# Weaving two chunks of a split projection, and reordering the tail of an experts' stage

**Trace summary.** The page is one execution under the profiler, slowest core; times in us unless marked ns, Lnnn a source line. Parts: engine busy times, 40 slices in busy tenths (PEclk is TensorE's granted clock), DMA queues, the critical chain, the costliest instruction groups (busy, mean ns, idle before and its releaser), DMA issues. The chain is left out here.

```text
span 1625.7 us, 37265 instructions
## 1 busy us (share of the span) xinstructions
PE 1517.8 (93%) x15431; PEld 1231.6 (76%) x15431; DVE 935.3 (58%) x1113; ACT 768.4 (47%) x973; POOL 117.6 (7%) x66
## 2 busy tenths in 40 slices
PE   7998899999999999999999999889999898999996
PEld 6996777899999899998887888865555564555552
DVE  3496433367664568655201425576786676777774
ACT  4446226244433567431113225235676575766673
POOL 0321400002341000002100000000000000000000
PEclk9999999999999999999999999999999999999998
DMA  8657348545555445542032224349998999999992
GB/s 265 182 181 231 115 142 259 181 141 172 183 183 185 150 140 171 156 156 79 29 104 64 92 78 137 135 178 350 408 407 339 389 377 407 408 408 370 408 385 115
DMA packets 197468, 360.11 MB, mean 222 GB/s; under 512 B 12237, under 2 KB 140730, under 8 KB 197178
## 3 DMA queue, kind: packets, MB, share of 16 engines
q1 hardware_dynamic: 197306, 357.82, 61.8%
HBM read 355.03 MB, written 1.05 MB: 219 GB/s over the span
## 5 line engine op out<-in xcount | busy, mean ns | idle before, releaser
L350 PE MATMUL psum<-proj_r 128*128 128x256 f32 x1456 | 364.5, 289 | 14.6 <-DVE proj_r L335 7.8
L351 PE MATMUL psum<-proj_r 128*128 128x256 f32 x1456 | 361.6, 287 | 0.0
L319 DVE TENSOR_TENSOR ring_r<-ring,proj_r 128x2048 fp32r<-128x2048 f32 x94 | 226.4, 2409 | 162.5 <-ACT proj_r L314 161.7
L350 PEld LDWEIGHTS psum<-proj_r 128*128 128x128 f32 x1456 | 285.6, 196 | 18.2 <-issue 9.0
L2315 DVE COPY ring<-proj 128x2048 f32 x189 | 226.8, 1223 | 116.6 <-PE psum L3020 68.5
L351 PEld LDWEIGHTS psum<-proj_r 128*128 128x128 f32 x1456 | 285.6, 196 | 0.1
L314 ACT ACTIVATE proj_r<-ring 128x2048 fp32r<-128x2048 f32 x93 | 177.5, 1909 | 108.0 <-PE psum L354 107.6
L1733 ACT ACTIVATE ring<-proj 128x1024 f32 x188 | 191.3, 1051 | 11.0 <-issue 8.2
L354 PE MATMUL psum<-proj_r,ring_r 128*128 128x256 f32 x1456 | 190.1, 284 | 2.6 <-DVE ring_r L319 2.6
L354 PEld LDWEIGHTS psum<-proj_r,ring_r 128*128 128x128 f32 x1456 | 181.6, 192 | 3.0 <-DVE ring_r L319 2.8
L440 PE MATMUL psum<-u,ring 128*128 128x256 f32 x512 | 123.6, 387 | 6.1 <-ACT proj L1566 6.1
(11 more groups left out here) (527 smaller groups left out, 2308.4 us busy)
## 6 DMA issues: line engine op xcount, KB each, us to landing
ring<-in_w_in SPq DMA_DIRECT2D x65, 1024.0 KB, 5.3
proj<-in_w_exp_gate SPq DMA_DIRECT2D x128, 512.0 KB, 7.6
proj<-in_w_exp_up SPq DMA_DIRECT2D x128, 512.0 KB, 9.7
proj<-in_w_exp_down SPq DMA_DIRECT2D x128, 512.0 KB, 8.4
ring<-in_w_ada SPq DMA_DIRECT2D x24, 1024.0 KB, 7.8
ring<-in_w_ffn_in SPq DMA_DIRECT2D x22, 1024.0 KB, 5.1
ring<-in_w_ffn_out SPq DMA_DIRECT2D x11, 1024.0 KB, 4.9
ring<-in_w_out SPq DMA_DIRECT2D x8, 1024.0 KB, 5.0
```

The source lines that it names most:

```text
L319: dve.tensor_tensor(ring_r[:, at.slot, :], ring[:, at.slot, :], self.heads[at.buffer].bitcast(F32), ALU.subtract) \
L350: pe.matmul(dst, w, xh, start=start, stop=False, skip_group_check=True)
L351: pe.matmul(dst, w, xl, start=False, stop=False, skip_group_check=True)
```

**Old kernel.**

- median of 3 runs: 1626.17 us (1624.17 to 1631.38)
- the profiled execution: 1627.56 us, its span 1625.7 us
- mean granted clock of PE: 0.98
- busy PE / DVE / ACT / POOL: 93% / 58% / 47% / 7%
- DMA: 360.11 MB, mean 222 GB/s
- second output projection, merge and mix: about 982 to 1043 us
- experts: about 1088 to 1617 us

**Reference program.**

```python
# first block
merged = g_a * (y_a @ w_o_rwkv) + g_b * (y_b @ w_o_att)
h = h + merged @ w_out
...
# second block
merged = jax.nn.sigmoid(gate_a) * (y_a @ w_up_gdn[l]) + jax.nn.sigmoid(gate_b) * (y_b @ w_up_dil[l])
x = x + gt1 * (merged @ w_out[l])
h2 = _rms(x, g_ffn[l]).astype(x.dtype) * (1.0 + sc2) + sh2
x = x + gt2 * moe_ffn(h2, w_router[l], router_bias[l], w_exp_gate[l], w_exp_up[l], w_exp_down[l],
                      w_sh_gate[l], w_sh_up[l], w_sh_down[l])
...
# moe_ffn: 64 experts of width 256, the best 8 for each token, and one shared expert
a = jnp.einsum('td,edf->tef', hb, w_gate)
u = jnp.einsum('td,edf->tef', hb, w_up)
return jnp.einsum('tef,efd->td', jax.nn.silu(a) * u * cb[..., None], w_down)
```

**Change tried.**

1. In both output projections the first two of the four mix chunks are multiplied together (`mix_two`): the first chunk with the first half of the input, the second chunk's heads with it, and then both with the second half. ScalarE makes the second half's heads behind the second mix chunk's heads, no longer ahead of them.
2. The matmuls that spread the last scale (`gain_spread`) stand in front of the second output projection, no longer behind the norm that follows it.
3. In the experts, adding back is cut by blocks of 128 tokens: block 0, then the gathering, then block 1. ScalarE copies the gathered input ahead of the second half of the third down piece.
4. At the end of the experts the barrier is gone. Each block of tokens has a signal of its own (`rows_summed`), for which VectorE waits before it scales this block.

```diff
@@ act_out @@
-                if c == chunks - 4:
-                    for i in range(2):
-                        act.wait_ge(*reached("merged_ready", o.merged_before + i + 1))
-                        act.activation(o.mix.xh[i], merged[:, 4 * i:4 * i + 4, :], ACT.Copy).then_inc(sig("input_heads"), 1)
+                i = c - (chunks - 4)
+                if i in (0, 1):
+                    act.wait_ge(*reached("merged_ready", o.merged_before + i + 1))
+                    act.activation(o.mix.xh[i], merged[:, 4 * i:4 * i + 4, :], ACT.Copy).then_inc(sig("input_heads"), 1)
@@ new @@
+        def mix_two(pe, o, one, two):
+            by_half = [[columns_by(o.mix, bank[2 * at.parity])[half * KD:(half + 1) * KD] for half in range(2)] for at in (one, two)]
+            pe.wait_ge(evacuated, one.linear + 1)
+            pe.wait_ge(hi_made, one.split + 1)
+            pe.wait_ge(*reached("input_rests", o.before + o.n + 1))
+            heads_by(pe, o.mix, one, by_half[0][0])
+            pe.wait_ge(lo_ready, one.split + 1)
+            rests_by(pe, one, by_half[0][0])
+            pe.wait_ge(evacuated, two.linear + 1)
+            pe.wait_ge(hi_made, two.split + 1)
+            heads_by(pe, o.mix, two, by_half[1][0])
+            pe.wait_ge(*reached("input_rests", o.before + o.n + 2))
+            heads_by(pe, o.mix, one, by_half[0][1])
+            rests_by(pe, one, by_half[0][1]).then_inc(multiplied, 1)
+            heads_by(pe, o.mix, two, by_half[1][1])
+            pe.wait_ge(lo_ready, two.split + 1)
+            rests_by(pe, two, by_half[1][0])
+            rests_by(pe, two, by_half[1][1]).then_inc(multiplied, 1)
@@ pe_out @@
+                if i == 2:
+                    mix_two(pe, o, at, Chunk(place, c + 1, c + 1, None))
+                if i in (2, 3):
+                    if finished:
+                        finished(c - (chunks - 3))
+                    continue
@@ pool @@
-            st.end()
             pool.wait_ge(*reached("moe_scaled", 2))
@@ act, experts @@
                 if half.pairs == 2:
                     down_of_block(half, 2, 0)
-                    down_of_block(half, 2, 1)
                 copy_filled(half, 2 * half.half + 1)
                 if half.pairs == 2:
+                    down_of_block(half, 2, 1)
                     down_of_block(half, 3, 0)
                     down_of_block(half, 3, 1)
             out_heads_of(halves_of_blocks[-1])
-            st.end()
@@ dve, end @@
-            st.end()
             for b in range(TB):
+                dve.wait_ge(*reached("rows_summed", b + 1))
                 for half in range(2):
                     at = slice(half * 512, half * 512 + 512)
                     dve.tensor_tensor(out_tok[:, b, at], bank[2 * b + half], gain_row[:, at], ALU.mult).then_inc(sig("moe_scaled"), 1)
@@ pe @@
-            pe_out(pe, place, out_2, 2, 10)
-            st.end()
-            pe_norm(pe, 4, 1)
             for k in range(KD):
                 last = pe.matmul(bank[5 + k // 4][:, k % 4 * P:(k % 4 + 1) * P], mods[:, 5 * KD + k:5 * KD + k + 1].to_broadcast([P, P]), ident,
                                  start=True, stop=True)
             last.then_inc(sig("gain_spread"), 1)
+            pe_out(pe, place, out_2, 2, 10)
+            st.end()
+            pe_norm(pe, 4, 1)
@@ pe, experts @@
-            def give_back(half, end=False):
+            def give_back(half, blocks=range(TB), end=False):
                 pe.wait_ge(*reached("out_rests_made", half.n + 1))
                 rows_ = back[half.odd][half.part, half.half * S:(half.half + 1) * S]
-                for b in range(TB):
+                for b in blocks:
                     for n in range(2):
                         for j, piece in enumerate((out_heads, out_rests)):
-                            pe.matmul(bank[2 * b + n], rows_[:, b * P:(b + 1) * P], piece[half.part, n * 512:(n + 1) * 512], start=False, stop=(end and j == 1),
+                            last = pe.matmul(bank[2 * b + n], rows_[:, b * P:(b + 1) * P], piece[half.part, n * 512:(n + 1) * 512], start=False, stop=(end and j == 1),
                                       skip_group_check=True)
+                    if end:
+                        last.then_inc(sig("rows_summed"), 1)
...
                 if before is not None:
-                    give_back(before)
+                    give_back(before, [0])
                 else:
                     shared_out()
                 fill(half, 2 * half.half + 1)
+                if before is not None:
+                    give_back(before, [1])
             out_of(halves_of_blocks[-1])
-            give_back(halves_of_blocks[-1], True)
-            st.end()
+            give_back(halves_of_blocks[-1], end=True)
```

More of the change, by code:

```diff
@@ L149 @@
     "mix_copied": [("y_att_copied", 2), ("y_dil_ready", 2)],
-    "pe_before_blocks": [("scores_turned", 1), ("u_turned", 2), ("places_made", 1), ("shared_gate_made", 1), ("shared_up_made", 1), ("shared_made", 1)],
+    "pe_before_blocks": [("scores_turned", 1), ("u_turned", 2), ("places_made", 1), ("shared_gate_made", 1), ("shared_up_made", 1), ("shared_made", 1), ("rows_summed", 2)],
     "dve_milestones": [("norm1_ready", 1), ("one_less_ka_ready", 1), ("token_shifted", 1), ("kk_inverse", 1), ("kk_ready", 1), ("cum_ready", 2), ("bk_ready", 2), ("ar_ready", 1), ("bonus_ready", 1),
@@ L355, in multiply_split, with heads_by, rests_by @@
             last.then_inc(multiplied, 1)
+        def heads_by(pe, sp_, at, products):
+            for o, (xh, xl), dst, start, stop in products:
+                w = sp_.heads[at.buffer][:, o:o + P]
+                pe.matmul(dst, w, xh, start=start, stop=False, skip_group_check=True)
+                pe.matmul(dst, w, xl, start=False, stop=False, skip_group_check=True)
+        def rests_by(pe, at, products):
+            for o, (xh, xl), dst, start, stop in products:
+                last = pe.matmul(dst, ring_r[:, at.slot, o:o + P], xh, start=False, stop=stop, skip_group_check=True)
+            return last
         def heads_by(pe, sp_, at, products):
```

**Effect.** The edit saved 1.1% of the run time.

| | before | after |
|---|---|---|
| median, first chip (4 runs each) | 1625.91 us | 1609.87 us |
| median, another chip (16 and 7 runs) | 1628.66 us | 1614.10 us |
| the profiled execution (first chip) | 1627.56 us, span 1625.7 us | 1610.00 us, span 1608.2 us |

The change made the kernel faster: ratio 0.9892 on the first chip (95% interval 0.9865 to 0.9919), 0.9907 on the other (0.9881 to 0.9933).

What follows compares the result with a forecast made beforehand. Each stretch was taken as bound differently: TensorE's input waits in the projections, nearly saturated DMA in the experts, scalings and an addition at the end. 6.5 + 3 + 1.2 = 10.7 us gave 1615.5 us, range 1607 to 1624.

Steps and rivals of the forecast that it cites:

- the three places: Both output projections with what follows (6.5 us), the experts (3 us) and the end (1.2 us), each bound by something else.
- The gaps in the output projections: Both output projections: moved matmuls fill TensorE's wait for the second half of its input; 2.5 us from each gap.
- The clock behind these gaps: Behind the gaps in both output projections: matmuls no longer run at the lower clock; 1 us more.
- Spreading the scale in idle time: Second output projection and norm: the gain's spreading moves into idle time, as PE waits after the norm anyway; 0.5 us.
- Nothing later can absorb it: Upstream of the routing: the 6.5 us won there reach the end whole, as the routing waits for it.
- The experts: Adding back the second token block fills PE's 9.8 us of waits for the gathered input copy; counted as 3 us.
- the discount: Experts: PE's gain is mostly held back by nearly saturated DMA and VectorE's 34.7 us of weight waits; only 3 us counted.
- The end: After the experts' last matmul: two of the four scalings now run under block 1's matmuls; 1.2 us.
- The feared loss: Experts: later down copies free pieces late, costing 0.5 us in each of 31 halves; about 1634 us; slower 0.08.

**Why the time fell by 14.6 to 16 us where 10.7 was forecast.**

The forecast was 1615.5 us, in the range 1607 to 1624, and the kernel took 1609.9 us (1614.1 us on another chip, where the kernel before took 1628.7). The direction and the three places were right. The main cause of the outcome is that TensorE set the pace in all three before: it stood still for 3.45 and 4.33 us in the output projections, and 15 times for some 0.7 us in the experts, and the change gave it work for these times. The weaves win 4.4 and 4.2 us and the experts 7.4 to 7.6 us, of which about 6 us go when the new order there is taken back alone; 2.3 to 4.5 us are given back in the norm and the routing. All touched stretches together gave 13.8 and 15.9 us in two profiled executions of the changed kernel; the rest of what single executions differ by lies in stretches that the change doesn't touch (3.7 us won in one, 3.3 us lost in the other).

**The gaps in the output projections: right.** The forecast took 2.5 us from each. The waits fell from 3.45 to 0.57 us and from 4.33 to 1.46 us, 2.9 us each, which are just the 24 matmuls at 0.12 us that moved into them. With both weaves alone taken back the kernel took 1620.3 us, 0.9945 of the kernel before instead of 0.9892 to 0.9907, so 6.2 to 8.6 us more; the wait of 4.33 us was back.

**The clock behind these gaps: right mechanism, undersized.** The forecast had 1 us for both. Each weave won 4.4 and 4.2 us, so 1.5 and 1.3 us beyond the gap, 2.8 us in all: behind the gap of 4.33 us PE's granted clock was 0.76 over 6 us, behind the one of 1.46 us it was 1.00.

**Spreading the scale in idle time: the effect was elsewhere.** 0.5 us were forecast for matmuls that leave the place behind the norm. As PE waits there anyway, their leaving only made that wait longer. What the move did was to keep PE busy in the 2.98 us of idle time in front of the second projection, so that the clock stayed up there (1.4 us); and to lengthen the idle time in front of the router's product from 2.20 to 3.98 us. With the spreading put back alone the kernel took 1612.1 us (ratio 0.9898), no measurable difference.

**"Nothing later can absorb it": wrong.** The routing does wait for what was won, but PE ran at the lower clock behind the second projection. The norm's product, before and after:

```profile
1050.00 3.69 PE L547 MATMUL psum<-work,cst 128*128 128x256 f32 x16 [2.42 <-DVE work L551]
```

```profile
1036.29 5.27 PE L560 MATMUL psum<-work,cst 128*128 128x256 f32 x16 [2.42 <-DVE work L564]
```

These are windows over the first 3.5 us of the norm's product, before, after, and with ScalarE's order in the experts alone put back (which changes nothing up to there):

```profile
1050.00:1053.50 3.50, 3.50 (x16) 3.11 (x17) 0.00 (x0) 1.13 (x2) 0.00 (x0) 1.00 0.82 268
```

```profile
1036.29:1039.79 3.50, 3.50 (x9) 2.85 (x10) 0.00 (x0) 1.13 (x2) 0.00 (x0) 0.54 0.91 273
```

```profile
1037.94:1041.44 3.50, 3.50 (x10) 2.89 (x11) 0.00 (x0) 1.13 (x2) 0.00 (x0) 0.60 0.94 276
```

The granted clock, the number behind POOL's, is 1.00 before and 0.54 and 0.60 after; the product's 16 matmuls took 3.69 us and 5.27 us. PE stood still for 2.42 or 2.43 us ahead of it in every kernel. All five profiled executions that had both the weave and the moved spreading lost the clock there (5.27 to 5.38 us); the three that lacked one of them, or both, kept it (3.69 us each). How these two, which end well before, bring this about is not shown by the runs. Over the whole of the norm and the routing the mean granted clock was 0.96 before, 0.82 in the execution that lost 4.5 us and 0.89 in the one that lost 2.3 us; with the weave or the spreading alone put back it was 0.92, and 0.6 us were lost.

**The experts: the term that was mis-sized.** The forecast was 3 us, as the weights' stream was nearly saturated and VectorE waited 34.7 us for pieces, so that a faster PE would be held back. The changed kernel won 7.4 to 7.6 us between the routing and the last half; with the experts' orders put back as before, the stretch from the first output product to that of the last full half took 484.5 us instead of 478.6, and the kernel 0.9940 of the time before instead of 0.9892 to 0.9907. With only TensorE's order put back the kernel took 1618.4 us, and the changed kernel 1614.1 us on the same chip.

Where the discount went wrong, PE's own waits show. VectorE's waits for pieces of weights grew from 36.6 to 84.2 us, but PE's waits for the copies that VectorE makes of them only from 4.9 to 5.3 us: nearly all of VectorE's waits lay ahead of PE's need. What PE had waited for was ScalarE's copy of the gathered inputs, 10.7 us in 15 times, and this went to nothing.

A part was held back all the same. PE's waits for VectorE's other products grew: for the hidden product from 9.4 to 10.4 us, and for the sums of weights that VectorE reads out of the bank of the gathering from 0.7 to 5.3 us. PE's idle time in the stretch fell by 4.6 us, from 26.5 to 21.9 us, and not by 10.7 us. The other 3.0 us are busy time (459.7 and 456.7 us), which fits the granted clock: PE was at the lower one for 10.2 us of the stretch before and for 3.4 us after.

And the stream does set a limit. Over the first eight halves the stream was full in both kernels (the DMA's share is 1.01), and there the changed kernel won nothing on the one before (125.9 and 126.3 us), though with the experts' orders alone put back these halves took 127.5 us. Over the whole stretch the share rose from 0.99 to 1.00, and the rate from 386 to 392 GB/s: which fits a gain taken from time in which the stream had not been full. In the changed kernel PE no longer sets the pace alone. In three executions with both new orders (two of the changed kernel, one with the spreading put back) PE was busy for 456.7, 458.0 and 459.2 us, and yet the stretch took 478.6, 478.4 and 478.2 us: where PE lost time to the clock, it waited less. That the stream is what holds it there is argued from these figures; no run tested it.

**The end: right, and a little more.** 1.2 us were forecast. From PE's last matmul to the end of the span it took 8.2 us before and 6.45 us after, 1.8 us less: 1.2 us by the two scalings that moved beside the matmuls, and 0.6 us because VectorE's last addition, which runs beside GpSimd's, took 1.76 us instead of 2.34 us. Both come to the same thing: VectorE's addition ends 1.1 us behind GpSimd's in both kernels, and GpSimd's, which waits for the first block's scalings, now begins 0.3 us ahead of the end of PE's last matmul and no longer 1.5 us behind it. Just ahead of it, 0.9 us had been lost, as the adding back of the last full half ran at 0.63 us a matmul instead of 0.39.

**The feared loss did not come.** The fear was that ScalarE's later down copies would free pieces of weights later and cost the saturated stream 0.5 us in each half. The changed kernel has no wait of PE for a down copy in the experts, and the stream moved more in the same time, not less (392 GB/s over the stretch, 386 before).

**What to carry over.**

Where a stream is nearly saturated, look at the compute engine's own waits before discounting a gain: waits of the engine that feeds it may lie ahead of the need, and here VectorE's waits for weights could more than double while PE's waits for its copies stayed the same. But count all of the compute engine's waits afterwards: of the 10.7 us that were taken away here, 6 us came back as waits for VectorE. To end a wait, two things must hold at once, work on the engine that waits and an early start of what it waits for; with either alone 9 to 11 us of the waits stayed. Time won in front of a serial stretch isn't safe, as the granted clock of PE behind it can change: compare the same product in both traces.

**What was not expected of the hardware.**

- The same product of 16 matmuls behind the same 2.4 us of idle time took 3.69 us in three kernels and 5.27 to 5.38 us in five executions of others, at a granted clock of 1.00 and of 0.54 to 0.60 over its first 3.5 us where this was read. The two groups differ in work that PE did 10 us and more earlier; how that decides it is open.
- VectorE's addition of 128x1024 float32 from SBUF takes 1.22 us elsewhere in this kernel, and 2.34 us at the end beside GpSimd's addition of the same size. It ends 1.1 us behind GpSimd's in the kernel before (1622.40 and 1621.31 us) and after (1604.88 and 1603.80 us), however early it began. The Trainium skill's page "SBUF — State Buffer", section "SBUF: two separate sides", says that a VectorE operation with two SBUF inputs and a GpSimd operation that reads SBUF hold the port pair which they share for a whole instruction, while the other is blocked; the two traces agree with that, as VectorE needs nearly the whole of its usual 1.22 us after GpSimd has ended.
